# Attention of a two-block model on one core: three rotating banks for the value sums, one bank for the transposes, and each sum rounded one quad later

## The chip, the core and the metric

The kernel runs on one core of a Trainium2 chip. The metric is the time of one execution on the device in microseconds (us). The program is one launch: a first block (an RWKV-7 branch, a short convolution, a cross-attention to 256 memory rows, an MLP) and a second block (a gated delta rule and a stick-breaking attention), over 1024 positions of 1024 features. The change touches the cross-attention alone.

## The reference, cut to what matters

```
def memory_cross_attention(h, mem_n, w_q, w_kv, w_xo):
    q = (h @ w_q).reshape(bsz, s, N_XHEADS, XHEAD_DIM)        # 1024 positions, 4 heads of 256
    k, v = jnp.split(mem_n @ w_kv, 2, axis=-1)                # 256 memory rows
    ...
    scores = jnp.einsum("bshd,bmhd->bhsm", q, k).astype(jnp.float32) / math.sqrt(XHEAD_DIM)
    probs = jax.nn.softmax(scores, axis=-1).astype(v.dtype)
    o = jnp.einsum("bhsm,bmhd->bshd", probs, v).reshape(bsz, s, D_MODEL)
    return o @ w_xo
```

## The kernel before

The queries, the keys and the values are made in earlier stages. `attention` (L2730) works in 32 steps: step n is one head (n // 8) and one tile of 128 positions (n % 8). Four steps are a quad, g = n // 4, half a head: 512 positions.

What a step takes, engine by engine:

- TensorE: `score(n)` (L2761) makes the 128x256 scores in bank n % 4 of PSUM from two products over 128 features each. They run in four passes, since fp32 runs as two. Later `pe.transpose` (L2791) turns the two 128x128 halves of the step's probabilities, also in four passes, into bank 4 + n % 2. Once a quad `sum_values(g)` (L2771) makes the products of the values with the turned probabilities: two halves e of the head's features, in banks 6 and 7, two products each, eight passes of 512 columns.
- VectorE: `peak(n)` (L2838) takes the largest score (L2841) and negates it (L2845). Later it takes the reciprocal of the total (L2862) and scales the probabilities by it (L2864, semaphore `normed`). Once a quad `take_rest(g)` (L2847, L2852) subtracts the rounded sum from the sum in PSUM and stores what is left, `branch_lo`.
- ScalarE: `exp(n)` (L2807, L2812), then the copy of the turned probabilities from PSUM (L2828, semaphore `copied`). Once a quad `round_sums(g)` (L2815, L2819) rounds the two banks of sums into `branch_hi`.

The order is written out by hand: each engine works through its own list and waits for semaphores. The lists run ahead of one another. In step n, TensorE does the scores of step n + 3, then the transposes of n (after `normed` n + 1 and after the copy of step n - 2). VectorE does the peak of n + 2, then the scaling of n. ScalarE does the exponential of n + 1, then the copy of n. The work that comes once a quad stands at fixed places:

- the products of quad g - 1 behind the transposes of step 4g + 1,
- the rounding of quad g - 1 behind the copy of step 4g + 2,
- the rest of quad g - 1 behind the scaling of step 4g + 3.

After step 31 TensorE goes straight on with the first tile of the next product (`following.multiply_early`, L2803), over eight k, and in it, at k = 6, stands the last quad's `sum_values`. GpSimd splits two tiles of that product's weights beside the first steps and is idle after that. SyncE loads the keys and values of the heads 2 and 3 as their buffers come free (L2752).

Of the kernel before, what the change touches and what calls it, by code (L numbers as in the profile page):

```python
# [5 lines left out]
F32 = mybir.dt.float32  # L6
# [5 lines left out]
P = 128  # L12
SEQ = 1024
HALF = 512
# [23 lines left out]
def wait(eng, sem, value):  # L38

    if not (isinstance(value, int) and value <= 0):  # L40
        eng.wait_ge(sem, value)  # L41
# [409 lines left out]
def at_h(c, off, name, shape, dt=F32):  # L451

    return c.nc.alloc_sbuf_tensor_at(name, shape, dt, offset=c.h_base + off)
# [2218 lines left out]
def load_head(c, sp, hd):  # L2672

    s = hd % 2
    sp.dma_start(c.xa_k[:, s], c.scratch["mem_k"][2 * hd:2 * hd + 2].rearrange("k p n -> p k n")).then_inc(c.xa_loaded[s], 16)
    sp.dma_start(c.xa_v[:, s], c.scratch["mem_v"][:, :, hd * XD:(hd + 1) * XD].rearrange("m p n -> p m n")).then_inc(
        c.xa_loaded[s], 16)
# [52 lines left out]
def attention(c, following):  # L2730

    nc = c.nc
    k_in, v_in, loaded = c.xa_k, c.xa_v, c.xa_loaded
    prob = at_h(c, BRANCH + 8192, "xa_prob", [P, 4, N_MEM])
    p_t = at_h(c, BRANCH + 12288, "xa_prob_t", [P, 2, 2, HALF])
    top, neg, total = (at_h(c, BRANCH + 20480 + 32 * n, f"xa_{name}", [P, 4]) for n, name in enumerate(("top", "neg", "total")))
    scored, turned, summed = c.sem("xa_scored"), c.sem("xa_turned"), c.sem("xa_summed")
    exps, copied, rounded = c.sem("xa_exps"), c.sem("xa_copied"), c.sem("xa_rounded")
    tops, normed, split = c.sem("xa_tops"), c.sem("xa_normed"), c.sem("xa_split")
    ps = c.ps  # L2740

    n_steps = N_XHEADS * TILES
    quads = n_steps // 4

    with nc.Block() as block:

        @block.sync
        def _(sp):
            following.load_first(sp)
            for hd in range(2, N_XHEADS):  # L2750

                sp.wait_ge(summed, 2 * (hd - 1))  # L2752
                load_head(c, sp, hd)

        @block.gpsimd
        def _(pool):
            following.split_first(pool)

        @block.tensor
        def _(pe):  # L2760
            def score(n):  # L2761
                hd, t = divmod(n, TILES)
                pe.wait_ge(loaded[hd % 2], (hd // 2 + 1) * 32)

                wait(pe, exps, n - 3)
                for k in range(2):
                    last = pe.matmul(ps[:, n % 4, 0:N_MEM], c.q[:, 2 * hd + k, t * P:(t + 1) * P], k_in[:, hd % 2, k],
                                     start=k == 0, stop=k == 1)
                last.then_inc(scored, 1)

            def sum_values(g):  # L2771
                hd = g // 2
                pe.wait_ge(copied, 4 * g + 4)

                wait(pe, split, 2 * g)
                for e in range(2):
                    for m in range(2):
                        last = pe.matmul(ps[:, 6 + e], v_in[:, hd % 2, m, e * P:(e + 1) * P], p_t[:, g % 2, m],
                                         start=m == 0, stop=m == 1)
                last.then_inc(summed, 1)  # L2780

            for n in range(3):
                score(n)
            for n in range(n_steps):
                if n + 3 < n_steps:
                    score(n + 3)
                pe.wait_ge(normed, n + 1)

                wait(pe, copied, n - 1)
                for m in range(2):  # L2790
                    last = pe.transpose(ps[:, 4 + n % 2, m * P:(m + 1) * P], prob[:, n % 4, m * P:(m + 1) * P], c.ident[:])  # L2791
                last.then_inc(turned, 1)
                if n % 4 == 1 and n > 4:
                    sum_values(n // 4 - 1)

            def before(k):
                if k == KT - 2:
                    sum_values(quads - 1)
                pe.wait_ge(split, 4 * (k // 2) + (2 if k % 2 else 1))
                pe.wait_ge(split, 4 * (k // 2) + (4 if k % 2 else 3))  # L2800

            pe.wait_ge(exps, n_steps)
            following.multiply_early(pe, [([ps[:, 0], ps[:, 1]], range(KT))], c.br_hi, c.br_lo, before)  # L2803

        @block.scalar
        def _(act):
            def exp(n):  # L2807
                act.wait_ge(tops, 2 * n + 2)

                wait(act, turned, n - 3)  # L2810
                one = slice(n % 4, n % 4 + 1)
                act.activation(prob[:, n % 4], ps[:, n % 4, 0:N_MEM], ACT.Exp, bias=neg[:, one],  # L2812
                               accum_out=total[:, one]).then_inc(exps, 1)

            def round_sums(g):  # L2815
                hd, h = divmod(g, 2)
                act.wait_ge(summed, g + 1)
                for e in range(2):
                    act.copy(c.br_hi[:, 2 * hd + e, h * HALF:(h + 1) * HALF], ps[:, 6 + e]).then_inc(rounded, 1)  # L2819

            exp(0)
            for n in range(n_steps):
                if n + 1 < n_steps:
                    exp(n + 1)
                act.wait_ge(turned, n + 1)

                wait(act, summed, n // 4 - 1)
                act.copy(p_t[:, n // 4 % 2, :, (n % 4) * P:(n % 4 + 1) * P],  # L2828
                         ps[:, 4 + n % 2, 0:2 * P].rearrange("p (m n) -> p m n", n=P)).then_inc(copied, 1)
                if n % 4 == 2 and n > 4:  # L2830
                    round_sums(n // 4 - 1)
            round_sums(quads - 1)

        @block.vector
        def _(dve):
            v = c.v_steps

            def peak(n):  # L2838
                one = slice(n % 4, n % 4 + 1)
                dve.wait_ge(scored, n + 1)  # L2840
                dve.tensor_reduce(top[:, one], ps[:, n % 4, 0:N_MEM], AX_X, ALU.max).then_inc(tops, 1)  # L2841
                dve.wait_ge(tops, 2 * n + 1)

                wait(dve, exps, n - 3)
                dve.tensor_scalar(neg[:, one], top[:, one], -1.0, None, ALU.mult).then_inc(tops, 1)  # L2845

            def take_rest(g):  # L2847
                hd, h = divmod(g, 2)
                for e in range(2):
                    cut = slice(h * HALF, (h + 1) * HALF)  # L2850
                    dve.wait_ge(rounded, 2 * g + e + 1)
                    dve.tensor_tensor(c.br_lo[:, 2 * hd + e, cut], ps[:, 6 + e], c.br_hi[:, 2 * hd + e, cut].bitcast(F32),  # L2852
                                      ALU.subtract).then_inc(split, 1)

            peak(0)
            peak(1)
            for n in range(n_steps):
                if n + 2 < n_steps:
                    peak(n + 2)
                one = slice(n % 4, n % 4 + 1)  # L2860
                dve.wait_ge(exps, n + 1)
                v.mark(dve.reciprocal(total[:, one], total[:, one]))  # L2862
                v.wait(dve)
                dve.tensor_scalar(prob[:, n % 4], prob[:, n % 4], total[:, one], None, ALU.mult).then_inc(normed, 1)  # L2864
                if n % 4 == 3 and n > 4:
                    take_rest(n // 4 - 1)
            take_rest(quads - 1)


# [1454 lines left out]
def first_block(c):  # L4324
# [21 lines left out]
    query(late)  # L4346
    xo_weights = residual_weights(c, d["w_xo"][0])
    attention(c, xo_weights)
    up_weights, hidden = mlp(c)
    late = LateNorm(c, "norm_mlp", up_weights, h, "norm_mlp")  # L4350
# [28 lines left out]
```

## Time and profile before

| | us |
|---|---|
| median of 3 runs | 3122.69 |
| lowest and highest | 3117.15, 3126.64 |
| the profiled execution | 3120.36 |
| its span, first to last instruction | 3118.6 |
| attention's steps, from the first score to the last transposes, in that execution | about 1109 to 1184 from the span's start |

The profile is of one execution. Its page gives for each engine the busy time and its share of the span. The trace answers questions on a stretch: a timeline lists instructions in order of time, with start, length (several of one kind are merged, with their number), and in square brackets how long the engine had been idle ahead of one, and whose work ended that. PE is TensorE's products and transposes, PEld its loads of weights, which run ahead of the products. A length spans start to end of the merged instructions, and neighbours overlap, so the distance from start to start is what one costs. A time in the timeline is from the span's start.

### The profile page before, as it was taken

The numbers are of one execution on the slowest core, as the hardware profiler recorded it, in microseconds if no ns is written. First come the engines' busy times: TensorE is split into PE (matmuls) and PEld (weight loads), VectorE is DVE, ScalarE is ACT, GpSimd is POOL, SyncE is SP. The second block draws the span as 40 slices with busy tenths as digits, with TensorE's granted clock in tenths as the row PEclk, the third lists the DMA queues.
The fourth block names the chain that finished last, engine by engine and source line by source line (L and its number), as shares of the span: only waits on it lengthen the run. The fifth ranks groups of instructions, "written<-read, shape, count | busy, mean of one in ns | idle before, by whom it ended". The sixth has DMA issues, their size and how long they took to land. (4 is left out here: it accounts for less than half of the span.)

```text
span 3118.6 us, 48840 instructions
## 1 busy us (share of the span) xinstructions
PE 2951.2 (95%) x20526; PEld 2341.4 (75%) x20526; DVE 1536.0 (49%) x1539; ACT 766.0 (25%) x1098; POOL 1042.4 (33%) x531
## 2 busy tenths in 40 slices
PE   7998888999999989999999999999998899978898
PEld 6776777778878757788888888777886778855687
DVE  6554443333475253741615245777677323378640
ACT  5432222320011032100100001333323323256301
POOL 1331113344344412444444444311212444300242
PEclk9999999999999999999999999999999899999999
DMA  6243432442141101111111111122234334321231
GB/s 211 72 135 113 98 88 73 132 124 68 49 127 54 54 27 41 47 47 47 47 47 47 47 47 47 34 84 73 81 105 126 104 92 129 109 73 42 80 103 73
DMA packets 326263, 249.66 MB, mean 80 GB/s; under 512 B 46050, under 2 KB 293017, under 8 KB 326090
## 3 DMA queue, kind: packets, MB, share of 16 engines
q1 hardware_dynamic: 325834, 247.08, 26.7%
q8 instruction: 133, 2.18, 0.3%
q14 instruction: 40, 0.33, 0.0%
q10 hardware_dynamic: 256, 0.07, 0.0%
HBM read 187.86 MB, written 59.12 MB: 79 GB/s over the span
## 5 line engine op out<-in xcount | busy, mean ns | idle before, releaser
L160 POOL TENSOR_TENSOR w_hi<-w_raw,ones 128x1024 fp32r<-128x1024 f32 x170 | 412.1, 2424 | 1308.3 <-PE ps L279 823.8
L279 PE MATMUL ps<-h_hi,w_hi 128*128 128x512 f32 x2224 | 709.1, 400 | 6.8 <-POOL w_lo L176 3.7
L279 PE MATMUL ps<-h_lo,w_hi 128*128 128x512 f32 x2224 | 686.5, 390 | 0.0
L279 PE MATMUL ps<-h_hi,w_lo 128*128 128x512 f32 x2224 | 686.4, 390 | 0.0
L279 PEld LDWEIGHTS ps<-h_hi,w_hi 128*128 128x128 f32 x2224 | 416.0, 188 | 124.2 <-issue 36.9
L279 PEld LDWEIGHTS ps<-h_lo,w_hi 128*128 128x128 f32 x2224 | 418.1, 188 | 88.4
L279 PEld LDWEIGHTS ps<-h_hi,w_lo 128*128 128x128 f32 x2224 | 418.0, 188 | 88.2
L163 POOL TENSOR_TENSOR w_lo<-w_raw,w_hi 128x1024 fp32r<-128x1024 f32 x170 | 445.5, 2621 | 13.3
L653 ACT CAST hid_hi<-w_raw 128x512 f32 (+1 forms) x64 | 39.7, 621 | 574.1 <-DVE w_raw L681 574.1
L176 POOL TENSOR_TENSOR w_lo<-w_raw,w_hi 128x1024 fp32r<-128x1024 f32 x30 | 73.1, 2438 | 305.1 <-ACT w_hi L171 305.1
L279 PE MATMUL ps<-branch_hi,w_hi 128*128 128x512 f32 x512 | 162.3, 398 | 6.0 <-POOL w_lo L163 2.2
L279 PE MATMUL ps<-hid_hi,w_lo 128*128 128x512 f32 x512 | 161.6, 397 | 0.0
L279 PE MATMUL ps<-branch_lo,w_hi 128*128 128x512 f32 x512 | 161.2, 396 | 0.0
L279 PE MATMUL ps<-hid_lo,w_hi 128*128 128x512 f32 x512 | 161.2, 396 | 0.0
L279 PE MATMUL ps<-branch_hi,w_lo 128*128 128x512 f32 x512 | 160.2, 394 | 0.0
L279 PE MATMUL ps<-hid_hi,w_hi 128*128 128x512 f32 x512 | 159.9, 393 | 0.0
L681 DVE SCALAR_TENSOR_TENSOR w_raw<-w_raw 128x512 f32<-128x512 f32 x64 | 142.3, 2262 | 0.0
L697 DVE TENSOR_TENSOR x_t<-x_t,ps 128x1024 f32 (+1 forms) x24 | 29.3, 1221 | 221.1 <-PE ps L279 221.1
L3377 DVE RECIPROCAL p_root<-p_root 128x1024 f32<-128x1024 f32 x16 | 104.8, 6547 | 36.3 <-ACT p_root L3231 36.1
L279 PEld LDWEIGHTS ps<-branch_hi,w_hi 128*128 128x128 f32 x512 | 95.4, 188 | 31.8 <-issue 7.6
L279 PEld LDWEIGHTS ps<-hid_hi,w_hi 128*128 128x128 f32 x512 | 96.1, 188 | 23.9
L279 PEld LDWEIGHTS ps<-branch_hi,w_lo 128*128 128x128 f32 x512 | 96.1, 188 | 23.8
(449 smaller groups left out, 3902.3 us busy)
## 6 DMA issues: line engine op xcount, KB each, us to landing
w_raw<-in_w_in_dram SPq DMA_DIRECT2D x91, 512.0 KB, 5.0
w_raw<-in_w_up_dram SPq DMA_DIRECT2D x32, 512.0 KB, 4.1
w_raw<-in_w_down_dram SPq DMA_DIRECT2D x32, 512.0 KB, 4.1
kv_raw<-in_w_kv_dram SPq DMA_DIRECT2D x16, 512.0 KB, 5.0
mix_gates<-mix_sig SPq DMA_DIRECT2D x16, 512.0 KB, 3.0
mix_gate_b<-mix_gates SPq DMA_DIRECT2D x32, 256.0 KB, 4.1
mix_gates<-w_raw SPq DMA_DIRECT2D x16, 512.0 KB, 2.8
x_in<-in_x_dram SPq DMA_DIRECT2D x8, 512.0 KB, 9.1
```

The costliest lines, as they stand in the source:

```text
L160: pool.tensor_tensor(c.w_hi[:, s], c.w_raw[:, s], c.ones[:].unsqueeze(1).broadcast_to([P, KT, P]), ALU.mult).then_inc(c.w_rounded, 1)
L163: pool.tensor_tensor(c.w_lo[:, s], c.w_raw[:, s], c.w_hi[:, s].bitcast(F32), ALU.subtract).then_inc(c.w_split, 1)
L176: eng.tensor_tensor(c.w_lo[:, s], c.w_raw[:, s], c.w_hi[:, s].bitcast(F32), ALU.subtract).then_inc(c.w_split, 1)
L279: last = pe.matmul(o, w[:, s, k], a[:, k - offset, (half + h) * width:(half + h + 1) * width], start=(k == kts[0] and w is c.w_hi and a is ...
L653: act.copy(hid_hi[:, k, h * HALF:(h + 1) * HALF].rearrange("p a n -> p (a n)"), relu[:, h]).then_inc(rounded, 1)
L681: dve.scalar_tensor_tensor(out=relu[:, h], in0=relu[:, h], scalar=0.0, in1=relu[:, h], op0=ALU.max, op1=ALU.mult).then_inc(squared, 1)
L697: dve.tensor_tensor(rows, rows, c.ps[:, 4 + 2 * u:6 + 2 * u, :].rearrange("p b n -> p (b n)"), ALU.add).then_inc(down_free[u], 1)
L3377: v.mark(dve.reciprocal(root[:], root[:]))
```

## The change

`sums(g, e)` names the bank of a half of a quad's sums: banks 5, 6 and 7 in turn. The transposes of every step go to bank 4, so each must wait for the copy of the step before. The products of a half wait only until the half that had its bank three halves ago is subtracted. The rounding and the subtraction of quad g - 2 now stand at step 4g + 1, beside the products of quad g - 1 on TensorE; the rounding of the first half stands ahead of that step's copy and that of the second behind it. The last two quads are done after the loop.

```
+    def sums(g, e):
+        return ps[:, 5 + (2 * g + e) % 3]
...
-                wait(pe, split, 2 * g)
                 for e in range(2):
+                    wait(pe, split, 2 * g + e - 2)
                     for m in range(2):
-                        last = pe.matmul(ps[:, 6 + e], v_in[:, hd % 2, m, e * P:(e + 1) * P], p_t[:, g % 2, m],
+                        last = pe.matmul(sums(g, e), v_in[:, hd % 2, m, e * P:(e + 1) * P], p_t[:, g % 2, m],
                                          start=m == 0, stop=m == 1)
...
-                wait(pe, copied, n - 1)
+                wait(pe, copied, n)
                 for m in range(2):
-                    last = pe.transpose(ps[:, 4 + n % 2, m * P:(m + 1) * P], prob[:, n % 4, m * P:(m + 1) * P], c.ident[:])
+                    last = pe.transpose(ps[:, 4, m * P:(m + 1) * P], prob[:, n % 4, m * P:(m + 1) * P], c.ident[:])
...
-            def round_sums(g):
+            def round_sums(g, e):
                 hd, h = divmod(g, 2)
                 act.wait_ge(summed, g + 1)
-                for e in range(2):
-                    act.copy(c.br_hi[:, 2 * hd + e, h * HALF:(h + 1) * HALF], ps[:, 6 + e]).then_inc(rounded, 1)
+                act.copy(c.br_hi[:, 2 * hd + e, h * HALF:(h + 1) * HALF], sums(g, e)).then_inc(rounded, 1)
...
                 if n + 1 < n_steps:
                     exp(n + 1)
+                if n % 4 == 1 and n > 8:
+                    round_sums(n // 4 - 2, 0)
                 act.wait_ge(turned, n + 1)
...
                 act.copy(p_t[:, n // 4 % 2, :, (n % 4) * P:(n % 4 + 1) * P],
-                         ps[:, 4 + n % 2, 0:2 * P].rearrange("p (m n) -> p m n", n=P)).then_inc(copied, 1)
-                if n % 4 == 2 and n > 4:
-                    round_sums(n // 4 - 1)
-            round_sums(quads - 1)
+                         ps[:, 4, 0:2 * P].rearrange("p (m n) -> p m n", n=P)).then_inc(copied, 1)
+                if n % 4 == 1 and n > 8:
+                    round_sums(n // 4 - 2, 1)
+            for g in range(quads - 2, quads):
+                for e in range(2):
+                    round_sums(g, e)
...
-                if n % 4 == 3 and n > 4:
-                    take_rest(n // 4 - 1)
+                if n % 4 == 1 and n > 8:
+                    take_rest(n // 4 - 2)
+            take_rest(quads - 2)
             take_rest(quads - 1)
```

Three places in the order of the instructions. In the names, `xa_top` and `xa_neg` are the peak and its negative, `xa_total` the total, `xa_prob` the probabilities, `xa_prob_t` the turned ones, `branch_hi` and `branch_lo` the rounded sum and its rest. First VectorE, steps 7, 8 and the start of 9, before:

```order
L2841 TENSOR_REDUCE xa_top<-ps 128x1
L2845 TENSOR_SCALAR xa_neg<-xa_top 128x1
L2862 RECIPROCAL xa_total<-xa_total 128x1
L2864 TENSOR_SCALAR xa_prob<-xa_prob,xa_total 128x256
L2852 TENSOR_TENSOR branch_lo<-ps,branch_hi 128x512 x2
L2841 TENSOR_REDUCE xa_top<-ps 128x1
L2845 TENSOR_SCALAR xa_neg<-xa_top 128x1
L2862 RECIPROCAL xa_total<-xa_total 128x1
L2864 TENSOR_SCALAR xa_prob<-xa_prob,xa_total 128x256
L2841 TENSOR_REDUCE xa_top<-ps 128x1
```

and now, steps 8 and 9 and the start of 10:

```order
L2847 TENSOR_REDUCE xa_top<-ps 128x1
L2851 TENSOR_SCALAR xa_neg<-xa_top 128x1
L2868 RECIPROCAL xa_total<-xa_total 128x1
L2870 TENSOR_SCALAR xa_prob<-xa_prob,xa_total 128x256
L2847 TENSOR_REDUCE xa_top<-ps 128x1
L2851 TENSOR_SCALAR xa_neg<-xa_top 128x1
L2868 RECIPROCAL xa_total<-xa_total 128x1
L2870 TENSOR_SCALAR xa_prob<-xa_prob,xa_total 128x256
L2858 TENSOR_TENSOR branch_lo<-ps,branch_hi 128x512 x2
L2847 TENSOR_REDUCE xa_top<-ps 128x1
```

The two subtractions have moved from between the steps 4g + 3 and 4g + 4 to behind the scaling of step 4g + 1. Second ScalarE, before, from the copy of step 5 to that of step 7:

```order
L2828 COPY xa_prob_t<-ps 128x2x128
L2812 ACTIVATE xa_prob,xa_total<-ps,xa_neg 128x256
L2828 COPY xa_prob_t<-ps 128x2x128
L2819 CAST branch_hi<-ps 128x512 x2
L2812 ACTIVATE xa_prob,xa_total<-ps,xa_neg 128x256
L2828 COPY xa_prob_t<-ps 128x2x128
```

and now, from the copy of step 8 to that of step 10:

```order
L2832 COPY xa_prob_t<-ps 128x2x128
L2815 ACTIVATE xa_prob,xa_total<-ps,xa_neg 128x256
L2821 CAST branch_hi<-ps 128x512
L2832 COPY xa_prob_t<-ps 128x2x128
L2821 CAST branch_hi<-ps 128x512
L2815 ACTIVATE xa_prob,xa_total<-ps,xa_neg 128x256
L2832 COPY xa_prob_t<-ps 128x2x128
```

The two roundings stood between the copy of step 4g + 2 and the exponential of step 4g + 4; now they stand on both sides of the copy of step 4g + 1. TensorE's list is the same instruction for instruction; only its waits are others.

## Rows read from the trace of the kernel before

**Rows 1.** Busy time by stretch, TensorE's granted clock beside it.
```profile
core 0: us, PE busy (x) PEld busy (x) DVE busy (x) ACT busy (x) POOL busy (x), PEclk, DMA share, GB/s
...
1109.00:1124.00 15.00, 10.93 (x44) 7.81 (x45) 12.93 (x28) 5.94 (x19) 9.39 (x4) 0.89 0.25 70
1124.00:1184.00 60.00, 52.95 (x204) 32.04 (x203) 31.74 (x113) 26.66 (x90) 0.00 (x0) 1.00 0.06 18
```

**Rows 2.** Waits, 1124 to 1180 us: total, times, the longest.
```profile
ACT xa_prob_t L2828 <- PE ps L2791: 32.2, 19, 3.7
DVE xa_top L2841 <- PE ps L2767: 23.5, 12, 3.4
...
PE ps L2791 <- DVE xa_prob L2864: 6.0, 6, 1.0
```

**Rows 3.** Timeline of one quad (g = 3), TensorE.
```profile
1137.47 1.03 PE L2767 MATMUL ps<-xa_k,queries 128*128 128x256 f32 x4
...
1138.34 0.38 PE L2791 MATMUL ps<-ident,xa_prob 128*128 128x128 f32 x2
...
1138.56 1.03 PE L2767 MATMUL ps<-xa_k,queries 128*128 128x256 f32 x4
...
1139.66 0.44 PE L2791 MATMUL ps<-ident,xa_prob 128*128 128x128 f32 x2
...
1139.94 1.03 PE L2767 MATMUL ps<-xa_k,queries 128*128 128x256 f32 x4
...
1141.97 0.44 PE L2791 MATMUL ps<-ident,xa_prob 128*128 128x128 f32 x2 [1.00 <-DVE xa_prob L2864]
...
1142.95 0.31 PEld L2791 LDWEIGHTS ps<-ident,xa_prob 128*128 128x128 f32 x2
...
1143.33 3.60 PE L2778 MATMUL ps<-xa_prob_t,xa_v 128*128 128x512 f32 x8
...
1146.77 1.03 PE L2767 MATMUL ps<-xa_k,queries 128*128 128x256 f32 x4
```

**Rows 4.** Timeline of the same quad, VectorE.
```profile
1138.54 0.42 DVE L2841 TENSOR_REDUCE xa_top<-ps 128x1 f32<-128x256 f32 x1 [3.45 <-PE ps L2767]
...
1139.26 0.35 DVE L2864 TENSOR_SCALAR xa_prob<-xa_prob,xa_total 128x256 f32<-128x256 f32 x1
1139.65 1.29 DVE L2852 TENSOR_TENSOR branch_lo<-ps,branch_hi 128x512 fp32r<-128x512 f32 x2
1140.86 0.41 DVE L2841 TENSOR_REDUCE xa_top<-ps 128x1 f32<-128x256 f32 x1
...
1141.56 0.35 DVE L2864 TENSOR_SCALAR xa_prob<-xa_prob,xa_total 128x256 f32<-128x256 f32 x1
```

**Rows 5.** Timeline of the same quad, ScalarE.
```profile
1138.76 0.37 ACT L2828 COPY xa_prob_t<-ps 128x256 f32<-128x256 f32 x1 [3.68 <-PE ps L2791]
1139.03 1.08 ACT L2819 CAST branch_hi<-ps 128x512 fp32r<-128x512 f32 x2
1139.98 0.50 ACT L2812 ACTIVATE xa_prob<-ps,xa_neg 128x256 f32<-128x256 f32 x1
...
1142.45 0.37 ACT L2828 COPY xa_prob_t<-ps 128x256 f32<-128x256 f32 x1 [1.15 <-PE ps L2791]
1142.71 0.48 ACT L2812 ACTIVATE xa_prob<-ps,xa_neg 128x256 f32<-128x256 f32 x1
1143.08 0.20 ACT L2812 ACTIVATION_READ_ACCUMULATOR xa_prob<-ps,xa_neg 128x1 f32 x1
```

**Rows 6.** Timeline of the last steps.
```profile
1174.64 1.03 PE L2767 MATMUL ps<-xa_k,queries 128*128 128x256 f32 x4
...
1180.39 3.60 PE L2778 MATMUL ps<-xa_prob_t,xa_v 128*128 128x512 f32 x8
...
1183.83 0.60 PE L2791 MATMUL ps<-ident,xa_prob 128*128 128x128 f32 x4
...
1184.18 0.71 PE L279 MATMUL ps<-branch_hi,w_hi 128*128 128x512 f32 x2
1184.25 0.37 ACT L2828 COPY xa_prob_t<-ps 128x256 f32<-128x256 f32 x1 [2.82 <-PE ps L2791]
```

More of the change, by code:

```diff
@@ L2851, in take_rest @@
                     dve.wait_ge(rounded, 2 * g + e + 1)
-                    dve.tensor_tensor(c.br_lo[:, 2 * hd + e, cut], ps[:, 6 + e], c.br_hi[:, 2 * hd + e, cut].bitcast(F32),
+                    dve.tensor_tensor(c.br_lo[:, 2 * hd + e, cut], sums(g, e), c.br_hi[:, 2 * hd + e, cut].bitcast(F32),
                                       ALU.subtract).then_inc(split, 1)
```

## The prediction, made before the change was run

> **What bounds the kernel now.** I looked first at where the change acts: 75 us of a span of 3118.6. The table of busy time by stretch shows two phases [rows 1]. Up to 1124 us GpSimd is at work and VectorE is busy for 12.93 of 15 us: these first steps (0 to 5) are VectorE's, and the change moves nothing in them. From 1124 to 1184 TensorE is busy for 52.95 of 60 us and VectorE for only 31.74. So TensorE sets the pace, with holes. The list of waits names them [rows 2]: six times it waits 1.00 us, always in front of a transpose (L2791) for the scaled probabilities (L2864). VectorE and ScalarE themselves wait far longer for TensorE, up to 3.4 and 3.7 us at a time. They have room, but not where their work stands.
>
> The timeline of one quad shows the place [rows 3 to 5]. I count from the first score after a quad's products, 1137.47, as zero, and call the transposes of step n T(n), with g = 3:
>
> - 0.00 scores of step 4g+5; 0.87 T(4g+2); 1.09 scores of 4g+6. So four passes of scores take 0.87, and transposes 0.22 when nothing is waited for: 1.09 a step.
> - 1.07 VectorE's peak, 0.20 behind the end of its scores at 0.87; scaling of 4g+3 from 1.79 to 2.14; T(4g+3) at 2.19, 0.05 after the scaling; the next scores 0.28 later, 2.47 to 3.34.
> - 2.18 VectorE's two subtractions. Only behind them, at 3.39, comes the peak of 4g+6, whose scores were ready at 1.96; the scaling of 4g+4 is at 4.09 to 4.44, T(4g+4) at 4.50, though TensorE had been free since 3.34.
> - T(4g+5) loads at 5.48, the products of quad g begin at 5.86 and take 3.44, and the next quad begins at 9.30 (1146.77).
>
> The hole at T(4g+4) is thus VectorE's: 1.29 us of subtractions stand in front of a peak on which TensorE waits. During the products, VectorE has nothing to do for 3.45 us.
>
> **The change, part by part.**
>
> *Subtractions moved beside the products.* I redo the quad without them. All runs as before up to 2.14. The peak of 4g+6 can start when its scores are there, 1.96 + 0.20 = 2.16. From a peak's start to the start of the scaling it is 0.70 to 0.72 (1138.54 to 1139.26, 1140.86 to 1141.56) [rows 4], so the scaling ends at 2.16 + 0.72 + 0.35 = 3.23, and T(4g+4) may load at 3.29. TensorE is busy until 3.34: this hole closes. The scores of 4g+8 follow, 3.56 to 4.43. The peak of 4g+7 starts at 3.34 + 0.20 = 3.54, its step's scaling ends at 4.61, and T(4g+5) loads at 4.67, 0.24 after TensorE came free: **a smaller wait appears one step later**. The products begin 0.28 behind that, at 4.95 instead of 5.86. Saved: 0.91 us a quad.
>
> *Roundings moved as well.* Before, the two roundings (0.54 each) held back the exponential of 4g+4 to 1139.98, that is 2.51 [rows 5]; left there they would replace the subtractions as the hindrance, since a reciprocal needs the exponential's total, some 0.6 later, at 3.1: later than the 2.7 at which it is now wanted. They leave that place, the exponential goes at 1.55, and nothing is late. At their new place, the first rounding follows the exponential of 4g+6. The copy of 4g+4 is at 3.76, the exponential at 4.02, its accumulator read ends at 4.6, the rounding runs from 4.5 to 5.04. The subtraction of that half is then at 5.1 to 5.75. Its cover is VectorE's idle time under the products: both subtractions end by 6.7, and the peak that is wanted next (scores at 8.38 + 0.87) comes later. The copy of 4g+5 slips from 0.42 behind its transposes to about 0.5 behind; nobody wants it before the next quad's products.
>
> *The wait in the middle of the products.* The second half's products start at 4.95 + 1.72 = 6.67, weights at about 6.4, and need the first subtraction at 5.75. Margin 0.6 us, so I cost it at nothing. No row shows a wait there. Below nothing is excluded, as the eight passes run without a gap now; above, I take an exposed load of weights, 0.28, seven times: 2.0 us. I take zero, since the passes are nearest to the transposes, which have two waits in front and still follow their scores without a gap (1138.34 behind 0.87 of scores).
>
> *One bank for the transposes.* T(n) now needs the copy of step n - 1. The trip is: from transposes to copy 0.42 to 0.48 (1138.34 to 1138.76, 1141.97 to 1142.45), copy 0.37, release to TensorE between 0.05 (VectorE's, above) and 0.20 (TensorE's to VectorE): 0.84 to 1.05. TensorE's own step is 1.09, whose weights load 0.2 early. The tight places: T(4g+3) at 2.19 lets T(4g+4) go at 3.03 to 3.24, wanted at 3.29; T(4g+4) at 3.34 lets T(4g+5) go at 4.2 to 4.4, wanted at 4.67. So it is hidden as long as a score lies between two transposes. **Between T(30) and T(31) none does** [rows 6]: they run back to back at 1183.83, and the next tile starts 0.35 later, at 1184.18. Now T(31) waits for the copy, 0.42 + 0.37 (1184.25) + 0.06, and the tile starts 0.28 after that: 1.13 instead of 0.35, a loss of 0.78 us, once (0.93 at the longer release).
>
> The Trainium skill has a rule against this part: independent groups on TensorE should rotate through different banks of PSUM, so that evacuating one overlaps the next group's work (Perfetto Trace Analysis, Optimizing Tensor Performance). By it the sum would lose a wait at each step, the rival "one bank" below, where the row says that a score in between hides it.
>
> *The end.* Quads 6 and 7 are rounded after the loop. Quad 6 is rounded where it was (behind the copies, 1184.5) but for 0.4 us, and wanted by k = 6 some 8 us later: nothing. Quad 7 keeps its chain.
>
> **The sum.** The wait of 1.00 stands in six quads, in front of T(8), T(12) up to T(28). Five of them save 0.91. In the last the products of quad 6 start at 1180.39, 5.75 after 1174.64; now 4.95: 0.80. Together 5 x 0.91 + 0.80 - 0.78 = **4.6 us saved**. What follows hangs on semaphores and moves up as a whole. The profiled execution would go from 3120.36 to 3115.8. It lies 2.3 below the median of the runs, and measured times are compared by medians, so I forecast 3122.7 - 4.6 = **3118.1 us**.
>
> **The rivals.**
>
> *More is gained.* The small wait at T(4g+5) does not appear and the last copy is released at once: 6 x 1.15 = 6.9 us, so 3115.8. For it speaks only that my latencies are read from single rows; against it that VectorE's chain of 1.33 from scores to transposes exceeds TensorE's 1.09.
>
> *The middle wait bites.* If ScalarE's first rounding comes behind the copy of 4g+5 (5.15 to 5.5) in time, the first subtraction ends at 6.7 and the second half starts about 0.5 late, six times: 3.0 of 4.6 are lost, 3121.1. Against it stands the order, in which the rounding is ahead of that copy.
>
> *One bank costs at each step; slower.* The copy stands behind the next exponential on ScalarE. When that is not done as the transposes end, the trip grows by an exponential, 0.57 (1142.71 to 1143.28), from 0.84 to 1.05 up to 1.41 to 1.62. At 1.56 each of three steps a quad lasts 0.47 longer than TensorE's 1.09: 1.41 lost against 0.91 saved, six times, and 0.78 at the end: +3.8 us, 3126.5. It decides if the exponential of 4g+5 ends later than 3.76; I have it at 3.5, so the margin is 0.26. The rule on rotating banks (the Trainium skill, same page and section) would have it so. Against it: the exponential's peak is there at 1.7, long before.
>
> *Nothing moves.* The hole at T(4g+4) has a second cause that takes over, or the time returns at the end: 3122.7. The only other thing late there was the exponential, and it moves too.
>
> **How the numbers follow.** The forecast has 0.70, more gained 0.08, the middle wait 0.10, one bank 0.06, nothing 0.06. Measured runs of one kernel lie within about 0.3% of each other (3117 to 3127), and that is also what a comparison can tell: 9.4 us. TensorE's waits here sum to less than that, so all cases lie within 0.3%. Chances: faster 0.08 and slower 0.02, both by the scatter of medians; same 0.90. The range takes the cases from 3115.8 to 3121.1 and 4 us of scatter on either side: 3112 to 3125.
>
> **What would show it.** In the profile after: from one quad's first scores to the next 8.4 us instead of 9.30; no wait of 1.00 before a transpose, but about 0.25 at T(4g+5); L2858 under the products; the eight passes 3.44 long from first to next score; one wait of about 0.8 before T(31) on ScalarE's copy; from 1184 on everything 4.6 us earlier. A wait on the copy in front of other transposes, or on `branch_lo` inside the products, would prove me wrong, as would a quad longer than 8.8.

## The result, and the profile after

| | before | after |
|---|---|---|
| median, us | 3122.88 (12 runs) | 3116.27 (12 runs) |
| lowest to highest | 3117.15 to 3127.61 | 3113.72 to 3121.13 |
| profiled execution's span | 3118.6 | 3114.7 |

The ratio of after to before is 0.9983, with a 95% interval from 0.9976 to 0.9990: 5.3 us saved, between 3.1 and 7.5 (the two medians lie 6.6 apart). That is clear of no change at all, and smaller than the 0.3% named in the prediction.

A single run's span scatters by as much as the whole effect, so I read the place itself. From the first products of quad 0 to the first product of the next tile, the first row of L279 behind the last transposes, it is 1124.74 to 1184.18 before, 59.44 us, and 1126.35 to 1181.34 after, 54.99 us: **4.45 us saved**. The first steps, up to quad 0's products, took 15.85 us before and 15.68 after. The rest of the difference of spans lies outside attention and has both signs: the first scores came 1.78 us later (1108.89 and 1110.67), and what follows the tile's first product took 1.06 us less.

One quad of the changed kernel, TensorE in the timeline, from the scores of step 9 to those of step 13 (g = 1). It answers to [rows 3]. The quad shown there ends with the products of quad 2, the third in the trace (1124.74, 1134.04, 1143.33), so it is g = 2 and not g = 3 as it says; nothing else in its reading hangs on that.

```profile
1129.79 1.03 PE L2770 MATMUL ps<-xa_k,queries 128*128 128x256 f32 x4
...
1130.65 0.38 PE L2794 MATMUL ps<-ident,xa_prob 128*128 128x128 f32 x2
...
1131.98 0.44 PE L2794 MATMUL ps<-ident,xa_prob 128*128 128x128 f32 x2
...
1132.26 1.03 PE L2770 MATMUL ps<-xa_k,queries 128*128 128x256 f32 x4
...
1133.06 0.20 PEld L2794 LDWEIGHTS ps<-ident,xa_prob 128*128 128x128 f32 x2 [0.18 <-DVE xa_prob L2870]
...
1133.12 0.38 PE L2794 MATMUL ps<-ident,xa_prob 128*128 128x128 f32 x2
...
1134.45 0.44 PE L2794 MATMUL ps<-ident,xa_prob 128*128 128x128 f32 x2
...
1134.73 3.60 PE L2781 MATMUL ps<-xa_prob_t,xa_v 128*128 128x512 f32 x8
...
1138.16 1.03 PE L2770 MATMUL ps<-xa_k,queries 128*128 128x256 f32 x4
```

Read from start to start, with 1129.79 as zero: the transposes of step 4g+3 at 2.19, as before; those of 4g+4 at 3.33, right behind their scores (2.47 to 3.34), where they stood at 4.50; those of 4g+5 at 4.66; the products at 4.94; the next quad at 8.37. The line of 4g+5 carries no wait in brackets for PE, yet the scores ahead of it ended at 4.42: a short idle of 0.24 shows only in the distance of the starts.

VectorE and ScalarE in the same quad, in the timeline, answering to [rows 4, 5]:

```profile
1131.94 0.42 DVE L2847 TENSOR_REDUCE xa_top<-ps 128x1 f32<-128x256 f32 x1
...
1132.66 0.35 DVE L2870 TENSOR_SCALAR xa_prob<-xa_prob,xa_total 128x256 f32<-128x256 f32 x1
...
1134.27 0.59 ACT L2821 CAST branch_hi<-ps 128x512 fp32r<-128x512 f32 x1
...
1134.89 0.69 DVE L2858 TENSOR_TENSOR branch_lo<-ps,branch_hi 128x512 fp32r<-128x512 f32 x1 [0.49 <-ACT branch_hi L2821]
1134.93 0.37 ACT L2832 COPY xa_prob_t<-ps 128x256 f32<-128x256 f32 x1
1135.20 0.59 ACT L2821 CAST branch_hi<-ps 128x512 fp32r<-128x512 f32 x1
...
1135.82 0.69 DVE L2858 TENSOR_TENSOR branch_lo<-ps,branch_hi 128x512 fp32r<-128x512 f32 x1 [0.24 <-ACT branch_hi L2821]
```

The peak of 4g+6 starts at 2.15 (3.39 before) and the scaling behind it at 2.87. The first rounding starts at 4.48, just ahead of the products; the second and both subtractions lie under them (4.94 to 8.37). The first subtraction ends at 5.79.

The waits of the changed kernel, 1124 to 1180 us (total, times, longest), answer to [rows 2]:

```profile
ACT xa_prob_t L2832 <- PE ps L2794: 25.9, 20, 3.7
DVE xa_top L2847 <- PE ps L2770: 14.4, 13, 3.4
...
PE ps L2794 <- DVE xa_prob L2870: 1.7, 2, 0.9
PEld ps L2770 <- DMA xa_v<-mem_v: 0.3, 1, 0.3
```

The six waits of 1.00 are gone. TensorE's waits of 6.0 have shrunk to 1.7, in two places outside the repeated quads (in front of T(4), 0.71, and of T(29), 0.94, which has no scores in front of it). One wait is new, and it is on a transfer; it is the load of weights for the scores of step 16, the first of head 2:

```profile
1141.96 0.73 PEld L2770 LDWEIGHTS ps<-xa_k,queries 128*128 128x128 f32 x4 [0.32 <-DMA xa_v<-mem_v]
```

Last, the end of the steps in the timeline, answering to [rows 6]:

```profile
1176.64 3.60 PE L2781 MATMUL ps<-xa_prob_t,xa_v 128*128 128x512 f32 x8
...
1180.08 0.38 PE L2794 MATMUL ps<-ident,xa_prob 128*128 128x128 f32 x2
1180.50 0.37 ACT L2832 COPY xa_prob_t<-ps 128x256 f32<-128x256 f32 x1 [2.33 <-PE ps L2794]
1181.01 0.41 PE L2794 MATMUL ps<-ident,xa_prob 128*128 128x128 f32 x2 [0.55 <-ACT xa_prob_t L2832]
...
1181.34 0.70 PE L279 MATMUL ps<-branch_hi,w_hi 128*128 128x512 f32 x2
```

From T(30) to the tile it is 1.26 us, where it was 0.35: T(31) waits for the copy of step 30.

### The profile page after: what moved, and what is told of

It reads as the page before. It is cut to its first block and busy times, and to the rows that moved or that the text cites. A ratio compares the mean times of both kernels' runs of the same rounds, so it can differ in the third digit from the quotient of the medians.

```text
span 3114.7 us, 48840 instructions
## 1 busy us (share of the span) xinstructions
PE 2951.6 (95%) x20526; PEld 2342.2 (75%) x20526; DVE 1542.4 (50%) x1539; ACT 767.2 (25%) x1098; POOL 1044.8 (34%) x531
## 5 line engine op out<-in xcount | busy, mean ns | idle before, releaser
L279 PE MATMUL ps<-h_hi,w_hi 128*128 128x512 f32 x2224 | 710.0, 400 | 6.8 <-POOL w_lo L176 3.7
L279 PE MATMUL ps<-h_lo,w_hi 128*128 128x512 f32 x2224 | 687.4, 390 | 0.0
L279 PE MATMUL ps<-h_hi,w_lo 128*128 128x512 f32 x2224 | 687.1, 390 | 0.0
L279 PEld LDWEIGHTS ps<-h_hi,w_hi 128*128 128x128 f32 x2224 | 416.7, 189 | 124.3 <-issue 36.6
L279 PEld LDWEIGHTS ps<-h_lo,w_hi 128*128 128x128 f32 x2224 | 418.6, 188 | 88.7
L279 PEld LDWEIGHTS ps<-h_hi,w_lo 128*128 128x128 f32 x2224 | 418.6, 188 | 88.2
L279 PE MATMUL ps<-branch_hi,w_hi 128*128 128x512 f32 x512 | 162.0, 397 | 6.1 <-POOL w_lo L163 2.3
L279 PE MATMUL ps<-hid_hi,w_lo 128*128 128x512 f32 x512 | 161.5, 397 | 0.0
L279 PE MATMUL ps<-hid_lo,w_hi 128*128 128x512 f32 x512 | 161.1, 396 | 0.0
L279 PE MATMUL ps<-branch_lo,w_hi 128*128 128x512 f32 x512 | 161.1, 396 | 0.0
L279 PE MATMUL ps<-branch_hi,w_lo 128*128 128x512 f32 x512 | 160.6, 395 | 0.0
L279 PE MATMUL ps<-hid_hi,w_hi 128*128 128x512 f32 x512 | 160.1, 393 | 0.0
L279 PEld LDWEIGHTS ps<-branch_hi,w_hi 128*128 128x128 f32 x512 | 95.4, 188 | 32.4 <-issue 7.8
L279 PEld LDWEIGHTS ps<-hid_hi,w_hi 128*128 128x128 f32 x512 | 96.1, 188 | 24.0
L279 PEld LDWEIGHTS ps<-branch_hi,w_lo 128*128 128x128 f32 x512 | 96.1, 188 | 23.6
```

The lines of the kernel that those rows point to most:

```text
L279: last = pe.matmul(o, w[:, s, k], a[:, k - offset, (half + h) * width:(half + h + 1) * width], start=(k == kts[0] and w is c.w_hi and a is ...
```

## The experiments

Each kernel was profiled once; its numbers are read from TensorE's timeline. "Quad" is the distance from the start of the products of one quad to that of the next; it is given for the quads 1 to 5 (the step from quad 5 to quad 6, with no scores left for T(29), takes 9.18 before and 8.37 after). From quad 6 to quad 7 the last transposes and six k of the next tile lie between. "Whole" is from quad 0's products to the tile.

| kernel | quad | quad 6 to quad 7 | whole |
|---|---|---|---|
| before | 9.29 | 12.28 | 59.44 |
| after | 8.37 | 13.17 | 54.99 |
| banks only | 9.29 | 13.08 | 60.25 |
| roundings at the old place | 8.53 | 13.08 | 55.67 |
| roundings behind the copy | 8.60 | 13.39 | 56.73 |
| copy twice | 8.38 | 13.36 | 55.19 |
| copy four times | 9.89 | 13.90 | 64.79 |
| last transposes in bank 3 | 8.37 | 12.29 | 54.02 |
| scores ahead | 8.07, two of 9.2 | 12.28 | 53.62 |
| scores ahead, keys early | 8.07 | 12.28 | 51.36 |

(In the last two, the whole starts one step of scores, 0.87 us, later in the work, since these now stand in front of the products. To compare, add 0.87: 54.49 and 52.23.)

### Is it the banks or the order?

The kernel before, with nothing but the banks of the change and the waits that belong to them (roundings, subtractions and copies read from the new banks at their old places):

```
-                wait(pe, split, 2 * g)
                 for e in range(2):
+                    wait(pe, split, 2 * g + e - 2)
...
-                        last = pe.matmul(ps[:, 6 + e], ...
+                        last = pe.matmul(sums(g, e), ...
...
-                wait(pe, copied, n - 1)
+                wait(pe, copied, n)
                 for m in range(2):
-                    last = pe.transpose(ps[:, 4 + n % 2, ...
+                    last = pe.transpose(ps[:, 4, ...
```

> The kernel before with only the banks changed: three banks for the sums, one for the transposes, roundings and subtractions where they stood before. My theory (the gain is the place of the subtractions, the one bank costs only between the last two transposes): quads stay at 9.30 us from first scores to first scores, the six waits of 1.00 stay, and the last transposes cost 0.9 more, so from the first score to the first product of the next tile 75.3 + 0.9 = 76.2 us. Rival, one bank costs at each step: quads of 9.6 us or more, waits for the copy in front of transposes inside the quads, 78 us or more. Rival, the third bank itself is what saves time: quads shorter than 9.2.

Measured: quads of 9.29, the whole 60.25, that is 0.81 more than before, all of it between T(30) and the tile (T(30) at 1184.09, the tile at 1185.25). From the first score it was 75.98. The hole stands where it stood; TensorE's timeline in this kernel, a T(4g+4):

```profile
1142.24 0.44 PE L2794 MATMUL ps<-ident,xa_prob 128*128 128x128 f32 x2 [1.00 <-DVE xa_prob L2867]
```

So the third bank saves nothing by itself, and the one bank for the transposes costs nothing inside the quads. The gain comes with the order of the work. Whether that order could do without the third bank, no run here shows. The Trainium skill says that consistent bubbles can mean too little SBUF or PSUM (Perfetto Trace Analysis, Optimization Strategy under Identifying Performance Opportunities). Here, a third bank for the sums without the order left the bubble at 1.00.

### Do the roundings have to move too?

The changed kernel, with the roundings back behind the copy of step 4g+2:

```
-                if n % 4 == 1 and n > 8:
-                    round_sums(n // 4 - 2, 0)
                 act.wait_ge(turned, n + 1)
...
-                if n % 4 == 1 and n > 8:
-                    round_sums(n // 4 - 2, 1)
-            for g in range(quads - 2, quads):
-                for e in range(2):
-                    round_sums(g, e)
+                if n % 4 == 2 and n > 4:
+                    for e in range(2):
+                        round_sums(n // 4 - 1, e)
+            for e in range(2):
+                round_sums(quads - 1, e)
```

> The changed kernel with the two roundings back behind the copy of step 4g+2, the subtractions left beside the products. As the prediction had it, the roundings would take the place of the subtractions as the hindrance: the exponential of 4g+4 goes at 2.5 instead of 1.6 us after the quad's first scores, the reciprocal at about 3.1 instead of 2.7, and T(4g+4) loads at about 3.7 instead of 3.3. Worked on from there, most of it is given back, since the small wait of 0.24 in front of T(4g+5) shrinks: quads of about 8.5 us instead of 8.37, 71.4 from first score to the next tile's first product. Rival, only the subtractions matter: quads of 8.37, 70.7. Rival, the roundings hinder as much as the subtractions did: quads of 8.8 or more, 73 or more.

Measured: quads of 8.53, from first score to the tile 71.24. The chain is in the timeline of this kernel: the exponential late behind the roundings, the reciprocal behind it, the transposes behind that.

```profile
1137.35 0.50 ACT L2815 ACTIVATE xa_prob<-ps,xa_neg 128x256 f32<-128x256 f32 x1
...
1137.97 0.16 DVE L2866 RECIPROCAL xa_total<-xa_total 128x1 f32<-128x1 f32 x1 [0.36 <-ACT xa_prob L2815]
...
1138.58 0.44 PE L2794 MATMUL ps<-ident,xa_prob 128*128 128x128 f32 x2 [0.24 <-DVE xa_prob L2868]
```

The quad's first scores are at 1134.85, so the exponential is at 2.50, the reciprocal at 3.12, T(4g+4) at 3.73. Of these 0.4 us, 0.24 are given back at T(4g+5), which now finds its probabilities ready. With the subtractions moved, moving the roundings as well is worth 0.16 a quad, of 0.92.

### What if the first rounding comes too late?

The changed kernel with `round_sums(n // 4 - 2, 0)` moved behind the copy, next to the other:

```
-                if n % 4 == 1 and n > 8:
-                    round_sums(n // 4 - 2, 0)
                 act.wait_ge(turned, n + 1)
...
                 if n % 4 == 1 and n > 8:
+                    round_sums(n // 4 - 2, 0)
                     round_sums(n // 4 - 2, 1)
```

> The changed kernel with both roundings behind the copy of step 4g+1. This is the rival of the middle wait made real. Theory: the first rounding starts 5.4 us after the quad's first scores, the first subtraction ends at 6.7, the second half of the products wants its weights at 6.4: TensorE waits about 0.4 in the middle of the products in six quads; quads of 8.8 us, from first score to the next tile 70.7 + 2.4 = 73.1. Rival: the wait is hidden by work already queued, quads of 8.37.

Measured: quads of 8.60, 0.23 longer, where 0.4 was expected; the wait is real and half as dear. The timeline, with PEld's wait in the middle of the products:

```profile
1142.31 3.82 PE L2781 MATMUL ps<-xa_prob_t,xa_v 128*128 128x512 f32 x8
...
1144.15 0.30 PEld L2781 LDWEIGHTS ps<-xa_prob_t,xa_v 128*128 128x128 f32 x2 [0.79 <-DVE branch_lo L2857]
```

The eight passes take 3.66 from start to the next scores (1145.97) instead of 3.44. The load of weights for the second half goes 1.84 behind the first product, and the four passes ahead of it end at 1.72. A load is followed by its product after some 0.1 us (0.11 between 1134.62 and 1134.73 in the changed kernel), not after its full length as I had put it: 1.84 + 0.11 - 1.72 makes the 0.22 to 0.23. Of the whole, 1.74 longer, six middle waits make 1.3. The rest, 0.45, lies in quad 0's own products, whose eight passes took 3.89 us (1124.89 to 1128.78). Busy time by stretch, over their first part in this kernel, with the granted clock behind POOL's column:

```profile
1124.80:1127.00 2.20, 2.20 (x6) 1.03 (x5) 0.91 (x4) 0.84 (x3) 0.00 (x0) 0.77 0.00 0
```

and over the same products in the changed kernel:

```profile
1126.30:1129.00 2.70, 2.70 (x9) 1.26 (x8) 1.00 (x4) 0.85 (x4) 0.00 (x0) 1.00 0.00 0
```

A part of the former thus ran at the lower of the clock's two levels, 1.2 GHz instead of 2.4; ahead of it TensorE had waited up to 1.12 us at a time. The changed kernel has its low stretch earlier, 0.57 from 1120 to 1124. The edit changes nothing ahead of step 9, so I do not put this down to it.

### How far is the one bank from being the pace?

The changed kernel with one copy to a spare buffer ahead of each copy of turned probabilities, and then with three:

```
+                for spare in spares:
+                    act.copy(spare[:, n % 2, :, 0:P], ps[:, 4, 0:2 * P].rearrange("p (m n) -> p m n", n=P))
                 act.copy(p_t[:, n // 4 % 2, :, (n % 4) * P:(n % 4 + 1) * P],
```

> The changed kernel with each copy of turned probabilities preceded by one to a spare buffer (256 elements more a step on ScalarE, 0.27 us): the trip from transposes to transposes through the one bank grows from 0.99 (0.48, 0.37, 0.14) to about 1.26. Theory, the trip is hidden with a margin of 0.1 to 0.3: T(4g+4) waits for the copy by about 0.15, most of it absorbed, quads of 8.4 to 8.55, the last pair of transposes 0.27 further apart, in all 71.2 to 72.2. Rival, the one bank is already the pace: each of three steps a quad grows by 0.27, quads of 9.2, 76.

Measured: quads of 8.38, the whole 55.19, 0.20 more, nearly all behind quad 6. There the last two transposes are 1.21 apart instead of 0.93 (the 0.27 expected), and the tile follows 0.23 behind them instead of 0.33. In the quads T(4g+4) did move, from 3.33 to 3.46 (1141.14 to 1144.60), but T(4g+5) hardly: 4.70 against 4.66. The profile puts the former down to VectorE, in the load's row:

```profile
1144.57 0.20 PEld L2795 LDWEIGHTS ps<-ident,xa_prob 128*128 128x128 f32 x2 [0.34 <-DVE xa_prob L2872]
```

But that scaling ended at 1144.35 and the copy at 1144.45: the copy came last. Such a name is to be checked against the ends.

> The changed kernel with three copies of the turned probabilities to spare buffers ahead of the wanted one in each step (0.81 us more on ScalarE a step). The trip through the one bank grows from 0.99 to 1.80, past the 1.65 at which the prediction had the gain of a quad used up. From rows: T(4g+3) loads 1.74 behind T(4g+2) at 2.6 instead of 2.2, T(4g+4) at 4.4, T(4g+5) at 6.2, so quads of about 9.9 us (before: 9.30), 6.5 us longer over six quads than the kernel before from the products of quad 0 to the next tile (59.4), after the 0.8 more between the last two transposes: 64 to 67. Rival: bank and copy do not matter at this size, since ScalarE waits 3 us a quad for TensorE: quads of 8.4 to 8.8.

Measured: quads of 9.89, the whole 64.79, 5.35 more than before the change. Now TensorE's waits name the copy (1124 to 1172 us), and its timeline has one in front of each of three transposes:

```profile
PE ps L2795 <- ACT xa_prob_t L2835: 6.2, 12, 0.5
```

```profile
1140.82 0.41 PE L2795 MATMUL ps<-ident,xa_prob 128*128 128x128 f32 x2 [0.52 <-ACT xa_prob_t L2835]
...
1142.61 0.41 PE L2795 MATMUL ps<-ident,xa_prob 128*128 128x128 f32 x2 [0.52 <-ACT xa_prob_t L2835]
```

From one transposes to the next it is 1.79 (1140.82 to 1142.61), and the sum 0.48 + 0.81 + 0.37 + 0.14 gives 1.80. This is the rival "one bank costs at each step", made real, though with longer copies and not with a copy behind a late exponential. (The 1.65 that the expectation ascribes to the prediction does not stand in it; what the prediction reckoned is taken up below.)

In the changed kernel the starts of two transposes with scores between them lie 1.14 to 1.33 us apart (2.19, 3.33, 4.66). The rule of the Trainium skill on rotating banks (Perfetto Trace Analysis, Optimizing Tensor Performance) bites here where the trip through the one bank is longer than what lies between two transposes: at the last pair, and in the quads at a trip of 1.80, hardly at 1.26, and not at 0.99.

### Can the last pair be mended?

```
-                wait(pe, copied, n)
+                turn_bank = 3 if n == n_steps - 1 else 4
+                if turn_bank == 4:
+                    wait(pe, copied, n)
```

> The changed kernel with the last step's transposes in bank 3, whose scores have been used, so that they wait for no copy. Theory: the 0.9 us between the last products' start and the next tile goes (13.17 back to 12.27), quads stay 8.37, from the products of quad 0 to the tile 54.1 instead of 55.0. Rival, the pair was held by something else (ScalarE's queue, the scaled probabilities): no change.

Measured: from the products of quad 6 to those of quad 7 12.29 instead of 13.17 (that is the distance which the expectation calls the one to the next tile), quads of 8.37, the whole 54.02. The last transposes run back to back again, in TensorE's timeline:

```profile
1177.68 0.60 PE L2796 MATMUL ps<-ident,xa_prob 128*128 128x128 f32 x4
1178.03 0.72 PE L279 MATMUL ps<-branch_hi,w_hi 128*128 128x512 f32 x2
```

The 0.9 us came from the one bank.

### Scores ahead of the products

```
-                if n + 3 < n_steps:
+                if n + 3 < n_steps and not (n % 4 == 2 and n > 4):
                     score(n + 3)
...
                 if n % 4 == 1 and n > 4:
+                    if n + 4 < n_steps:
+                        score(n + 4)
                     sum_values(n // 4 - 1)
```

> As the kernel with the last transposes in bank 3, and the scores of step 4g+5 in front of the products of a quad instead of behind them. Theory: of the two waits of 0.24 a quad one goes, quads of 8.10 us; but the scores of the heads 2 and 3 are now wanted 2.5 us after the products that free their buffers, and keys and values land 3.6 us after that: two quads are about 1 us longer, 9.1 to 9.2. Rival: the loads land in time, all quads 8.10. Other rival: the waits are not of that order, quads of 8.37.

The edit also keeps the last transposes in bank 3. Measured: 8.07, 9.22, 8.07, 9.18, 8.08. The two long ones are the changes of head; the waits (1124 to 1172 us) name the transfer, for the loads of weights and for the products:

```profile
PEld ps L2770 <- DMA xa_v<-mem_v: 2.2, 2, 1.1
...
PE ps L2770 <- DMA xa_v<-mem_v: 1.7, 2, 0.9
```

Then with the keys on a semaphore of their own and loaded earlier:

```
+                sp.wait_ge(scored, TILES * (hd - 1))
+                load_keys(c, sp, hd)
                 sp.wait_ge(summed, 2 * (hd - 1))
-                load_head(c, sp, hd)
+                load_values(c, sp, hd)
```

> As before, with the keys of the heads 2 and 3 on a semaphore of their own and loaded as soon as their last scores are made, the values still behind the products. Theory: all quads 8.10 us, no wait for a load; against the changed kernel 6 x 0.27 + 0.9 = 2.5 us less, 0.9975 of the kernel before by ratio with an interval of about 0.0008 on either side. Rival: another wait takes its place (VectorE's, 0.24 at the next transposes), quads of 8.37.

Measured: quads 1 to 5 of 8.07 each, no wait for a transfer, 52.23 on the common scale: 2.8 us less than the changed kernel, 7.2 less than the kernel before. Its median is 3116.04 (7 runs) beside 3124.03 before (11 runs), ratio 0.9973 (0.9962 to 0.9985): shorter than before, by 8.4 us with 4.7 to 11.9 in the interval. That interval overlaps the changed kernel's, so the times alone do not tell the two apart; the traces do. In TensorE's timeline one wait is left per quad, in front of the third transposes here:

```profile
1139.87 1.03 PE L2781 MATMUL ps<-xa_k,queries 128*128 128x256 f32 x4
1140.98 0.44 PE L2808 MATMUL ps<-ident,xa_prob 128*128 128x128 f32 x2
1141.25 1.03 PE L2781 MATMUL ps<-xa_k,queries 128*128 128x256 f32 x4
1142.12 0.38 PE L2808 MATMUL ps<-ident,xa_prob 128*128 128x128 f32 x2
```

The scores at 1139.87 end at 1140.74, and the transposes start 0.24 later.

## Why the prediction was right, and where it was off

- **Subtractions out of the way of the peak: right.** A quad from 9.30 to 8.39 was forecast, 8.37 measured. The peak of 4g+6 was forecast at 2.16 and is at 2.15, T(4g+4) at 3.34 and is at 3.33, the products at 4.95 and are at 4.94. With the old order and the new banks, nothing moved.
- **The smaller wait one step later: right**, 0.24 in front of T(4g+5).
- **Roundings that would take over: right in kind, and their worth was left open.** With the roundings at the old place, the forecast times of the reciprocal, 3.1, and of the exponential, 2.51, were met (3.12, 2.50), but more than half of that delay is absorbed by the same small wait: 0.16 a quad is left.
- **The middle wait: right that it does not bite**, with the first subtraction at 5.10 to 5.79. The margin was smaller than the 0.6 forecast: the second half's weights load at 6.23 (1136.02) and not at 6.4, so 0.44. As a rival it was priced at 3.0 us. Made real, it cost 0.22 to 0.23 a quad, 1.3 us: the exposed load was overrated.
- **The peak behind the subtractions: misread, without harm.** The prediction has VectorE next want the scores at 8.38 + 0.87. In the order of the list the peak of 4g+8 comes next, whose scores were ready before the products, and then the scaling for T(4g+6), which is wanted at 9.24. In the trace that peak starts at 6.64 (1136.43) and the scaling ends at 7.70, so there was room, 1.5 us of it, but for another reason.
- **The last pair of transposes: right in kind, mis-sized.** Forecast 0.78, measured 0.91. The release from ScalarE to TensorE took 0.14 (copy ends at 1180.87, transposes at 1181.01) and not 0.06, and the first product of the tile came 0.33 behind the transposes and not 0.28. With the longer release of 0.20, the prediction had 0.93. In the kernels with the banks only and with the roundings at the old place the release was 0.15, but the tile came 0.23 behind T(31), and the pair cost 0.81; where these 0.1 us come from stays open.
- **A step that it missed: the loads of keys and values.** I said that what follows hangs on semaphores and moves up. The scores of head 2, however, wait for a load that can only be issued behind the products of quad 1. The quad is 0.92 shorter and the load is not. Before, 4.58 us lay between its issue and those scores (1137.67 and 1142.25); now they are wanted some 3.3 us behind the issue (1138.36), and keys and values take until 1141.9. The scores' weights loaded 0.32 late, at 1141.96, and the scores began 0.25 late. Because T(4g+5) waits there anyway, it cost 0.05, once (a quad of 8.42). In the kernel with the scores ahead, the same load cost 1.1 us twice.
- **The rival "one bank costs at each step": rightly put low, but priced too high.** It was put at 0.06, with a margin of 0.26 us before the exponential gets in the way; the exponential of 4g+5 did end at 3.5 and the copy of 4g+4 started at 3.75. Doubling the copy, 0.27 more, cost next to nothing in the quads: the small wait in front of T(4g+5) serves as a buffer there too. The rival's price of 1.41 a quad counts three trips of 1.56 against three times TensorE's 1.09. But T(4g+2) to T(4g+5) already take 3.80 in the changed kernel (1130.65 to 1134.45), two waits of 0.24 among them. Reckoned from there, an estimate, three trips of 1.56 cost 0.88 a quad, about what the change saves, and the rival's 3126.5 was some 3 us too high. The four copies bear that out: three trips of 1.79 less 3.80 make 1.57, and 1.52 a quad was measured (9.89 against 8.37).
- **The sum.** 4.6 forecast; 4.45 in the trace, 5.3 (3.1 to 7.5) by the ratio of runs. The time of 3118.1 is above the measured 3116.27 by less than the spread of the runs. The runs alone would bear out anything from 3.1 to 7.5; it is the trace that bears out the sum. There it is six quads, 55.65 us before and 50.29 after, less 0.91 at the last pair.

What stays open: whether the subtractions could have gone under the products with two banks, for instance by splitting the products; this wasn't tried. And the steps up to quad 0, where VectorE sets the pace, were touched by none of these kernels.

## What to carry to other kernels

An engine that is half idle can still be what the busy one waits for, if a long piece of its work stands in front of a short one on which the other hangs. Move it to where the engine would wait anyway, and count what the moved work needs there: here a third bank, since the sums live one quad longer.

Write a quad as a list of starts, and redo the list with the piece taken out, to the end of the period. The gain of 1.17 at the hole (T(4g+4) from 4.50 to 3.33) became 0.92 a quad, as the next wait appeared 0.24 long; the same wait then absorbed most of a late exponential, a doubled copy and a late load.

When a loop gets shorter, look at each transfer that is issued inside it: its time stays.

## What was not expected

How little a late instruction costs once a slack of 0.24 us stands behind it: T(4g+4) later by 0.13 us (copy twice) cost 0.01 a quad, scores later by 0.25 (the load) 0.05, T(4g+4) later by 0.40 (roundings at the old place) 0.16. ScalarE's release of a bank to TensorE took 0.14 us (1180.87 to 1181.01), VectorE's release of probabilities 0.05 [rows 3, 4].
